# A variance's sum in another PSUM bank, and a gate's product later in the tile

**Profile.** One profiled execution on the slowest core, in us unless ns is written; L12 is line 12 of the kernel. 1 busy time (PEld: TensorE's weight loads), 2 busy tenths in 40 slices (PEclk: granted clock), 3 DMA queues, 4 the chain that ended last, 5 costly groups with the idle time before them and its releaser, 6 DMA issues. The chain is left out here.

```text
span 1544.0 us, 38860 instructions
## 1 busy us (share of the span) xinstructions
PE 1455.0 (94%) x16648; PEld 1379.9 (89%) x16648; DVE 720.9 (47%) x1216; ACT 556.1 (36%) x1105; POOL 148.3 (10%) x162
## 2 busy tenths in 40 slices
PE   6999999588988888989999999999999999999998
PEld 5999999566777766779999999999999999999998
DVE  6123333466666766443463444333444334443334
ACT  7442211255555555443343222232222332222321
POOL 3000000212232322231100000000000000000000
PEclk9999999799999999999999999999999999999999
DMA  7111110100000000321120111101110101111003
GB/s 192 37 49 42 42 53 14 33 5 4 4 4 4 4 18 18 104 96 42 44 67 28 55 54 33 49 28 53 54 54 27 52 29 54 54 27 54 27 0 117
DMA packets 82207, 66.67 MB, mean 43 GB/s; under 512 B 14625, under 2 KB 74187, under 8 KB 82091
## 3 DMA queue, kind: packets, MB, share of 16 engines
q1 hardware_dynamic: 80187, 64.36, 14.0%
q10 hardware_dynamic: 1840, 0.53, 0.2%
q0 software_dynamic: 64, 0.03, 0.0%
HBM read 59.52 MB, written 5.44 MB: 42 GB/s over the span
## 5 line engine op out<-in xcount | busy, mean ns | idle before, releaser
L106 PE MATMUL bank<-upper,w_first 128*128 128x384 f32 (+1 forms) x840 | 276.4, 329 | 4.3 <-DVE a_low L2094 2.9
L108 PE MATMUL bank<-upper,w_first 128*128 128x384 f32 (+1 forms) x840 | 274.6, 327 | 0.0
L2289 DVE TENSOR_TENSOR hT<-hT,bank 128x384 f32<-128x384 f32 (+1 forms) x384 | 198.4, 530 | 122.3 <-PE bank L108 119.8
L106 PE MATMUL bank<-u_hi,dw_hi 128*128 128x384 f32 (+1 forms) x768 | 250.7, 326 | 0.0
L108 PE MATMUL bank<-u_hi,dw_lo 128*128 128x384 f32 (+1 forms) x768 | 250.4, 326 | 0.0
L107 PE MATMUL bank<-u_lo,dw_hi 128*128 128x384 f32 (+1 forms) x768 | 250.2, 326 | 0.0
L2282 DVE TENSOR_TENSOR u_lo<-xn,u_hi 128x320 fp32r<-128x320 f32 (+1 forms) x96 | 51.5, 537 | 294.3 <-ACT u_hi L2244 294.3
L106 PEld LDWEIGHTS bank<-upper,w_first 128*128 128x128 f32 x840 | 158.2, 188 | 5.6 <-DVE a_low L2094 3.2
L106 PE MATMUL bank<-x_hi,w_hi 128*128 128x384 f32 (+1 forms) x480 | 160.3, 334 | 0.2 <-DVE x_lo L336 0.2
L107 PE MATMUL bank<-x_lo,w_hi 128*128 128x384 f32 (+1 forms) x480 | 158.4, 330 | 0.0
L108 PE MATMUL bank<-x_hi,w_lo 128*128 128x384 f32 (+1 forms) x480 | 158.4, 330 | 0.0
(11 more groups left out here) (303 smaller groups left out, 2361.3 us busy)
## 6 DMA issues: line engine op xcount, KB each, us to landing
w_stage<-in_w_up SPq DMA_DIRECT2D x32, 512.0 KB, 4.6
proj<-in_w_down SPq DMA_DIRECT2D x32, 512.0 KB, 3.6
proj<-in_x SPq DMA_DIRECT2D x18, 512.0 KB, 4.8
w_stage<-in_w_in SPq DMA_DIRECT2D x16, 512.0 KB, 3.8
w_stage<-in_w_in SPq DMA_DIRECT2D x8, 256.0 KB, 4.2
out_y_prompt<-w_stage SPq DMA_DIRECT2D x4, 512.0 KB, 2.8
w_stage<-in_w_out SPq DMA_DIRECT2D x6, 256.0 KB, 3.0
w_stage<-in_w_out SPq DMA_DIRECT2D x12, 128.0 KB, 3.1
```

The source lines that it names most:

```text
L106: pe.matmul(out, hi, x_hi, start=first, stop=False)
L108: return pe.matmul(out, lo, x_hi, start=False, stop=last)
L2289: dve.tensor_tensor(hT[:, m, c:c + n], hT[:, m, c:c + n], bank[dn_bank(b, j)][:, 0:n], ALU.add).then_inc(dn_add.sem, 1)
```

**Timings so far.**

| what | before |
|---|---|
| median of 3 runs | 1547.9 us (1544.8 to 1553.56) |
| the profiled execution's own time | 1545.82 us |
| its span | 1544.0 us |
| TensorE matmul busy | 1455.0 us (94%) |
| VectorE busy | 720.9 us (47%) |
| ScalarE busy | 556.1 us (36%) |
| GpSimd busy | 148.3 us (10%) |
| TensorE busy from 380 to 420 us, in the heads | 35.74 of 40 us |

**Task.**

```python
    mean = jnp.mean(y, axis=-1, keepdims=True)
    var = jnp.mean(jnp.square(y - mean), axis=-1, keepdims=True)
    y = ((y - mean) * lax.rsqrt(var + LNX_EPS)).reshape(B, T, R_WIDTH)
    y = y * lnx_w.astype(f32) + lnx_b.astype(f32)
    bonus = jnp.sum(rh * kh * r_k.astype(f32), axis=-1, keepdims=True) * vh
    out = (y + bonus.reshape(B, T, R_WIDTH)) * g.astype(f32)
```

```python
    kk = kk * lax.rsqrt(jnp.maximum(jnp.sum(kk * kk, axis=-1, keepdims=True), 1e-24))
```

**Change tried.** Two things move. The variance's sum `var^` goes from bank 6, where the keys' sum `kk'` is the filling before it, to bank 3, where `t2` is before it and `t4` behind it. And `out_gate`, the four products of the gate for tile j-1, goes from ahead of `scores(j, 1)` to between `read_inner(j)` and `transfers(j)`; `SCHEDULE` follows, and the gate's bank stays 5.

```diff
-            ("kk'", 6), ("asq", 6), ("p3", 0), ("tr_v", 4), ("tr_a", 7), ("t3", 2), ("var^", 6),
+            ("kk'", 6), ("asq", 6), ("p3", 0), ("tr_v", 4), ("tr_a", 7), ("t3", 2), ("var^", 3),
             ("p4", 1), ("s0a", 4), ("s0b", 7), ("t4", 3), ("bon", 6), ("p5", 0), ("z", 4), ("t5", 1),
-            ("gate^", 5), ("s1a", 7), ("s1b", 6), ("tr_b", 0), ("tr_k", 2),
-            ("wu0", 1), ("wu1", 3), ("pt0", 4), ("pm0", 7), ("q0", 1), ("q1", 3), ("tg0", 0), ("tg1", 2), ("o0", 6),
+            ("s1a", 7), ("s1b", 6), ("tr_b", 0), ("tr_k", 2),
+            ("wu0", 1), ("wu1", 3), ("pt0", 4), ("pm0", 7), ("q0", 1), ("q1", 3), ("gate^", 5), ("tg0", 0), ("tg1", 2), ("o0", 6),
...
                 corner_t(j)
-                if not first:
-                    out_gate(j - 1, j)
                 scores(j, 1)
                 turn_hats(j)
                 apply(j)
                 turn_probs(j, 0)
                 read_inner(j)
+                if not first:
+                    out_gate(j - 1, j)
                 transfers(j)
```

**Forecast.** TensorE was taken to set the pace in the heads (busy 35.74 of 40 us). Net gain 13.3 - 2.4 - 1 = 9.9 us, from 1547.9 to a forecast 1538 us, 8 times in 10 between 1531 and 1547.

**Outcome.** Faster: a run takes 0.56% less time than it did.

| what | before | after |
|---|---|---|
| median | 1545.72 us (15 runs, 1540.87 to 1554.83) | 1539.23 us (15 runs, 1528.42 to 1545.96) |
| ratio after to before | | 0.9944, 95% interval 0.9921 to 0.9966 |
| the profiled execution's own time | 1545.82 us | 1541.25 us |
| its span | 1544.0 us | 1539.4 us |

By the ratio the kernel is faster by 0.56%, which is 8.7 us of 1545.72. The medians alone differ by 6.5 us; the means of the runs, 1546.9 and 1538.1, differ by 8.8. In the profiled pair the difference is 4.6 us, and all of it lies in the heads. The table by stage of the kernel before, for three stretches: up to the first product of `out_centre` (L983), from there to the last one (eight tiles), and the rest. The columns are the stretch, its length, busy time of PE, PEld, DVE, ACT and POOL with instructions, granted clock, DMA share and GB/s.

What follows compares the result with a forecast made beforehand.

Steps and rivals of the forecast that it cites:

- one wait of TensorE that is gone: Variance's product (L988) in the heads: its wait for ScalarE's logarithm or another reading disappears in bank 3, winning 13.3 us.
- the product hides the next level's transpose: After t3 in the heads: the 1.10 us product covers the transpose; the next level starts some 1.6 us earlier.
- t4, the next filling of the new bank, would not wait for ScalarE to read the variance: Bank 3 in the heads: variance read at about 428.7, TensorE occupied to about 429, so no wait expected.
- the gate's move opens a wait of the second scores behind the bonus's product: Gate's old place in the heads: some 0.3 us of new wait per tile, 2.4 us back over eight tiles.
- only idle that moves: Rival for the hats' transposes: L864 waits less, but summed TensorE waits stay, ratio about 0.994; no chance given.
- the later loads of x cost 1 us at the end: Last tile: loads of x start about 5 us later and may cost 1 us.
- The granted clock: Rival over the whole kernel: time follows mean granted clock, with no difference at equal clock; no chance given.

**Why the prediction was right.**

**The main cause** is one wait of TensorE that is gone. In the eight tiles of the heads, the product that sums the variance stood behind the logarithm on ScalarE that read the keys' sum out of the same PSUM bank: 11.8 us in seven tiles, and 1.5 us in the last behind another reading of that bank. With this bank changed alone the kernel took 1534.6 us beside 1543.17 (ratio 0.9949, 0.9931 to 0.9968), within the noise as much as the whole change gains (0.9944, 0.9921 to 0.9966). With the new bank and the old wait put back it took 1540.81 us (0.9991, 0.9975 to 1.0007).

**That the product hides the next level's transpose: right.** The sum stands behind t3, a product of the inverse on TensorE whose result VectorE transposes for the next level; the forecast was that this level would start some 1.6 us earlier. In one tile, from the end of t3 to the start of the next level, it took 429.14 - 426.48 = 2.66 us before, and 423.29 - 422.31 = 0.98 us after, which is 1.68 us less. The transpose ended at 422.80, half a microsecond before the product let the next level start.

**That t4, the next filling of the new bank, would not wait for ScalarE to read the variance: right.** In that tile the reading ended at 424.38 and t4 started at 425.84; what held it back before that was a stop of 0.77 us inside the scores that no wait explains. No wait for this reading stands among TensorE's waits of the eight tiles.

**That the gate's move opens a wait of the second scores behind the bonus's product: right, and sized 2.4 us where the trace has 3.2 us.** The 0.3 us a tile that were forecast fit six tiles (0.28 to 0.43 us); one tile has no such wait, and the last has 1.23 us. In the time it cannot be seen: the gate's move alone gave a ratio of 1.0003 (0.9989 to 1.0018), and the whole change stands at 0.9944 beside 0.9949 for the bank alone. With the transposes of `turn_hats` put ahead of these scores on top of the whole change, the wait was gone and the kernel took 1530.72 us (0.9908, 0.9882 to 0.9935). That speaks for real idle, and not only idle that moves; the two intervals just overlap, so it is not shown.

**That the later loads of x cost 1 us at the end: not there.** The loads start 9.4 us ahead of the last product of `out_centre` in place of 14.9, so 5.5 us later, as forecast. But from that product to the end it took 905.24 us before and 905.46 after.

**A term was missing, and the number came out close in part by luck.** The sum was 13.3 us won, 2.4 and 1 given back, 9.9 net; the measured fall is 8.7 us (0.56%, interval 0.34 to 0.79%, or 5.3 to 12.2 us). The forecast held that nothing else would start to wait. In the eight tiles of the profiled pair the 13.3 us went, but idle that no wait explains (called "issue" in the profile) grew from 17.2 to 20.4 us, and the wait for the mask that VectorE puts on a level's result from 2.1 to 3.9 us. With the 3.2 us of the second scores 8.2 us came back, so that all waits fell by 5.0 us (34.6 to 29.6) and the span by 4.6.

Two parts of this repeat in the traces of all six kernels, three that have the removed wait (the kernel before, the gate's move alone, the old wait put back) and three that do not.

- In the last tile the sum's earlier start wins nothing. There TensorE waits 2.1 to 2.2 us for the mask in the three kernels with the old wait, and 3.7 to 3.8 us in the three without: VectorE first scales rows for the output projection, and from the start of t3 to the start of t4 it takes 5.05 us before as after. Of the 13.3 us the last tile's 1.5 were counted as a gain and were none.
- Between the variance's sum and t4 TensorE stops without a shown wait in none of the 24 tiles with the old wait, and in 10 of the 24 without it, for 0.2 to 0.8 us: 1.9 us in all with the whole change, 1.1 us with the bank alone, and 1.6 us with the transposes ahead of the scores as well. Why is open.

The rest of the growth can be scatter: in the eight tiles "issue" came to 21.0 us with the bank alone, 16.4 us with the old wait put back and 11.1 us with the gate's move alone. With these two parts and the 3.2 us of the second scores the sum is 13.3 - 1.5 - 1.9 - 3.2 = 6.7 us: 3.4 us were left out of the forecast and 0.8 us given back too little, and 1 us was charged that did not come. The measured interval holds this sum and the forecast of 9.9, so the time cannot tell them apart; it does not settle either whether the gain is over the 0.5% to which the forecast gave 0.57. A reader who subtracts a removed wait in full forecasts too much.

**The granted clock was a rival for the gain, and falls.** The mean clock was 0.9824 in the runs with the bank alone and 0.9819 in those before. Over all runs, each against the mean of its own kernel, 0.001 of clock goes with about 0.9 us; so this is worth some 0.5 us, an estimate, of the 8.7 us between their mean times.

**What to carry to other kernels.**

A wait that the profile puts down to a computation can be a matter of which buffer was picked: look up who read the bank last, and whether another bank was left earlier. When a product is moved, ask what it hid in its old place; here it hid VectorE's reading of the bank that the next product needs, and other products that were ready at that time could fill the hole. Ask in each tile what ends last once the wait is gone: in the last tile it was VectorE's mask, and nothing was won there. Count the gain of a removed wait by what the next ones take back: with the bank alone, of 13.3 us of waits some 8 us reached the time.

**What the runs showed of the hardware.**

**The same tile runs at different clocks from one execution to the next.** The stage of the same tile in two executions, first in the kernel after, then with the bank alone, where the gate's product stands in its old place (the numbers are the stretch, its length, busy time of PE, PEld, DVE, ACT and POOL with instructions, granted clock, DMA share and GB/s):

```profile
446.52:486.86 40.34, 36.24 (x1091) 29.51 (x1082) 25.53 (x49) 20.92 (x52) 11.52 (x13) 0.87 0.02 4
```

```profile
448.74:483.07 34.33, 31.34 (x1090) 25.30 (x1083) 25.64 (x49) 20.56 (x52) 11.59 (x13) 1.00 0.02 5
```

At a granted clock of 0.87 the tile took 6.0 us more than at 1.00, and 4.9 of them are busy time of TensorE for the same work; a removed wait is 1.63 us. A single pair of traces can therefore miss a gain widely: the spans of the profiled pair differ by 4.6 us where the ratio of the runs says 8.7, and with the bank alone by 13.6 us (1544.0 and 1530.4) where the ratio says 7.9.

The variance's product shows both levels of the clock. In the kernel before, its duration is (ns, least, median, most):

```profile
L988 PE MATMUL bank<-yq,ones_bd x18: 592/667/1192, 354.6 to 643.9; 128*128 128x512 f32 x18
```

592 and 1192 ns are the clock of 2.4 GHz and that of 1.2 GHz. In the Trainium skill, the page "TensorE: Matmul & The Clock Gate" (Part 1: The HAM clock gate) states that the clock gate has just these two levels and that the same kernel shows a different number of slow matmuls at its start from run to run. This case's traces agree with the two levels, with a factor of 2.01. Single matmuls of other runs are not on record here, but the mean granted clock of one kernel does change: over the 15 runs of the kernel after it lay between 0.976 and 0.988.

**TensorE stops inside a run of equal products.** In the timeline after, the scores halt for 0.77 us ahead of 425.44, behind eleven of sixteen products, and the trace shows no wait there.

All idle that no wait explains, inside such runs and between them, came to between 11.1 and 21.0 us in the eight tiles of the six kernels. What causes it was not tried.
